# Order of work in a two-layer hybrid trunk on one core: scores of attention pairs issued earlier, norm steps of an expert tile placed later in its units

## The chip, the core and the metric

One core of a Trainium2 chip runs the whole program. The metric is device time in microseconds. The engines are TensorE (PE, and PEld for its weight loads), VectorE (DVE), ScalarE (ACT), GpSimd (POOL) and SyncE (SP); DMAs are issued by SP and POOL. TensorE's clock was granted at 2.4 GHz for most of the span and at 1.2 GHz in short stretches; its mean over the span is 0.971 of full speed.

## What is computed

Two layers over 512 latent and 256 context tokens of width 1024. The reference, cut to what matters here:

```python
for l in range(DEPTH):                                   # DEPTH = 2
    need_ctx = l < DEPTH - 1
    ...                                                  # shift, scale and gate from the condition
    yx, yc = _hybrid_mixer(ux, uc, w_in[l], ..., need_ctx)
    x = _layer_norm(DEEPNORM_ALPHA * x + g1 * yx, ln1_w[l], ln1_b[l])
    fx = _peer(x * (1.0 + sc2) + sh2, peer_wq[l], peer_keys[l], peer_up[l], peer_down[l])
    x = _layer_norm(DEEPNORM_ALPHA * x + g2 * fx, ln2_w[l], ln2_b[l])
    ...                                                  # the same for ctx if need_ctx

# mixer: 4 mLSTM heads (normed per head, times sigmoid(o)) beside 8 heads of neighbourhood attention:
s_loc = q . k_band + bias;  s_ctx = q . k_context        # 256 window keys and 256 context keys
p = softmax(concat([s_loc, s_ctx]))
out = p[:256] @ v_band + p[256:] @ v_context

# _peer, for 128 tokens and 8 heads: 16 experts of 16384 per token and head
t1, i1 = top_k(s1, 16);  t2, i2 = top_k(s2, 16)          # two half keys
top, pos = top_k(t1[:, None] + t2[None, :], 16);  g = softmax(top)
act = gelu(einsum('td,tkd->tk', u, up[eidx]))
y = einsum('tk,tkd->td', g * act, down[eidx])
```

## The kernel before

Each engine has its own hand-written program, and the engines meet only through semaphores. A layer has four stages, parted by barriers (`meet`): the input projections; the mLSTM and then the attention; the output projection with the first layer norm and the start of routing; the experts. Layer 0 works on six tiles of 128 tokens (two of context, four latent), layer 1 on the four latent ones. So there are ten expert tiles.

**mLSTM rows and attention.** For each of the four mLSTM heads, TensorE makes scores (`head_scores`, L678) and then sums (`head_sums`, L692), and VectorE turns each sum into a row (`head_rows`, L1371 to L1378). The loop has one pass more than there are heads; in the last pass only the sums and rows of the last head are left. The attention works on pairs of heads: a pair is one block of 128 queries (four window bands; in layer 0 also two blocks of context queries) and two heads. Layer 0 has 24 pairs, of which the last eight are context pairs with half as many keys; layer 1 has 16. A pair goes this way: `scores` on TensorE (L714 window keys, L716 context keys) into two of four PSUM banks; `add_bias` (L1417) and `find_max` (L1423) on VectorE; two `exponent`s on ScalarE (L1027); two times `normalise` on VectorE (L1428 reciprocal, L1429 product); two times `turn` on TensorE, the transposes of the probabilities (L733); two times `keep_probT` on ScalarE (L1019); `values` on TensorE (L745); `keep_values` on VectorE (L1440). In step p of the loop, TensorE issues the scores of pair p, the two turns of pair p-1 and the values of pair p-2. Between them stand the norms of the mLSTM tiles, one a step (`head_norm`, L1399 to L1405, and `turn_mlstm`, L753), which need one square root on ScalarE (L1006).

**Expert tiles.** A tile has eight units, one per routing head, and a unit sixteen steps k, one per expert. GpSimd gathers into a ring of eight slots (L1174): 128 rows of 8 KB, the up and the down half of one expert for each token. VectorE multiplies the up half with u and sums it (`dot`, L1571). ScalarE applies the gelu (L1081). VectorE makes a diagonal matrix of gate times gelu (`make_diag`, L1562, two buffers), and TensorE weighs the down half with it in four passes of 512 columns (`weigh`, L836, reported as four matmuls) into two PSUM banks. The end of a weighing frees the ring slot for the gather eight steps on, and the diagonal buffer for the diagonal two steps on. In step k, VectorE does dot k, then diagonal k-1, then three steps of the routing of the unit two ahead (`route`, L1493 to L1541, all of it done by k=11), then what the lists below put there; at k=14 it normalises gates (`gate_norm`, L1554 to L1556). At k=8, TensorE makes the key scores of a unit three ahead (L808). At k=11, ScalarE takes the exponential of gates (L1069), which needs another table of functions than the gelu does.

What is left of a tile when its last weighing is done is *settled* inside the next tile: `settle` has nine steps on VectorE, namely product with the gate row (L1604), residual (L1607), two halves of statistics (L1609, L1611), their aggregate (L1613), and after a square root on ScalarE (`root`, L1075) the reciprocal (L1617), the normalisation (L1619), and the two affine steps (L1621, L1623). `modulate` makes the next tile's u in two steps (L1592, L1594), `turn_u` transposes it on TensorE (L800), `keep_uT` copies that on ScalarE (L1063). Where they stand is set by hand:

```python
SETTLE_FIRST = (2, 4, 6, 8, 10)     # steps k of unit 0
SETTLE_REST = (1, 3, 5, 7)          # of unit 1
MODULATE_AT = (2, 4)                # of unit 2
SQRT_AT = 13                        # ScalarE, unit 0
```

`turn_u` stands between units 2 and 3 on TensorE, `keep_uT` between units 4 and 5 on ScalarE. At a tile's start ScalarE copies the old accumulator out (L1108). Tiles 3 and 4 of layer 0, and the second and third of layer 1, are passes of one hardware loop; the others are written out, with inner loops over equal units.

## Time and profile before

| what | us |
|---|---|
| median of three runs (4533.02 to 4533.63) | 4533.48 |
| the profiled execution | 4533.35 |
| its span, first to last instruction | 4531.2 |
| attention, layer 0 (about 466 to 585) | 119 |
| attention, layer 1 (about 3024 to 3114) | 90 |
| experts, layer 0 (about 701 to 2667, six tiles) | 1966 |
| experts, layer 1 (about 3207 to 4513, four tiles) | 1306 |
| VectorE busy in the span | 3214.8 |
| TensorE busy in the span | 3799.6 |

All times below count from the start of the span. A window view cuts the span into stretches and tells for each how long every engine was busy and what the DMAs moved. A timeline lists single instructions, or runs of equal ones, with the idle time of the engine ahead of them and what ended it. Start to start is the measure to use there, since the reported lengths of neighbouring instructions overlap a little.

### The profile page before, as it was taken

The page shows a single profiled execution, that of the slowest core. Times are in us where ns is not written, and L with a number is a line of the kernel's source. Part 1 is how long each engine was busy: PE and PEld are TensorE (multiplying, and loading weights), DVE is VectorE, ACT ScalarE, POOL GpSimd, SP SyncE. Part 2 cuts the span into 40 slices and gives each one's busy share as a digit, 9 for nine tenths or more (in the row PEclk, how much of TensorE's full clock was granted, in tenths as well). Part 3 has the DMA queues.
Part 4 walks back from the last instruction along what each step waited for, and adds up shares of the span by engine and source line. Part 5 has one row for each costly group of instructions (what it writes and reads, how often), then busy time and mean ns, then how long its engine had stood idle before and what let it go on. Part 6 is the DMA issues. An engine that isn't in the chain of part 4 may idle for free.

```text
span 4531.2 us, 46775 instructions
## 1 busy us (share of the span) xinstructions
PE 3799.6 (84%) x11600; PEld 1792.0 (40%) x11600; DVE 3214.8 (71%) x8355; ACT 805.8 (18%) x2178; POOL 1550.5 (34%) x1425
## 2 busy tenths in 40 slices
PE   7998798887888888888888869988988888788886
PEld 3435554433333333333333335455543333333332
DVE  3106757788888878888888752085888888888885
ACT  2002421111111111111111121033221111111111
POOL 1100104444444444444444410011344444444442
PEclk8998999999999999999999999989999999999999
DMA  7632128999999999999999961123799999999998
GB/s 276 218 113 63 66 112 362 421 415 396 421 418 401 422 416 394 421 402 395 422 405 413 419 241 56 54 79 122 325 421 408 402 419 421 384 417 422 398 421 336
DMA packets 243589, 1486.11 MB, mean 328 GB/s; under 512 B 24960, under 2 KB 49792, under 8 KB 72688
## 3 DMA queue, kind: packets, MB, share of 16 engines
q0 software_dynamic: 191232, 1385.58, 74.7%
q1 hardware_dynamic: 52208, 98.79, 6.3%
q8 instruction: 62, 1.02, 0.1%
q14 instruction: 87, 0.71, 0.0%
HBM read 1477.87 MB, written 2.21 MB: 327 GB/s over the span
## 4 chain that ended last, share of the span: by engine, by line
PE 37%; DVE 21%; DMA 20%; issue 16%; POOL 3%; DVEq 1%; ACT 1%; SPq 0%; POOLq 0%; ACTq 0%; PEldq 0%
DMA arena<-in_updown,arena 18%; PE psum L836 13%; PE psum L808 6%; PE psum L643 4%; PE psum L658 3%; PE psum L778 3%; DVE arena L1562 3%; DVE arena L1571 2%; POOL arena L1174 2%; PE psum L663 2%; DVE arena L1531 1%; DVE arena L1536 1%; DVE arena L1534 1%; PE psum L692 1%; PE psum L733 1%
## 5 line engine op out<-in xcount | busy, mean ns | idle before, releaser
L836 PE MATMUL psum<-arena 128*128 128x512 f32 x5120 | 2429.6, 613 | 529.9 <-DVE arena L1562 529.3
L1174 POOL DMA_INDIRECT arena<-in_updown,arena x1280 | 1460.9, 1141 | 2050.9 <-PE psum L836 1635.0
L1571 DVE CUSTOM_DVE_ANT_0 arena<-arena 128x1024 bf16<-128x1024 f32 x1280 | 1566.5, 1224 | 364.6 <-DMA arena<-in_updown,arena 322.3
L836 PEld LDWEIGHTS psum<-arena 128*128 128x128 f32 x5120 | 919.6, 191 | 1958.9 <-DVE arena L1562 1137.9
L1081 ACT ACTIVATE arena<-arena 128x1 f32<-128x1 f32 x1280 | 258.9, 203 | 2694.0 <-DVE arena L1571 2688.5
L1562 DVE TENSOR_SCALAR arena<-CN,arena 128x128 f32<-128x128 f32 x1280 | 445.3, 348 | 185.4 <-PE psum L836 156.8
L808 PE MATMUL psum<-arena 128*128 (+1 forms) x1280 | 292.2, 382 | 5.6 <-DVE arena L1468 5.6
L808 PEld LDWEIGHTS psum<-arena 128*128 128x128 f32 x1280 | 244.7, 192 | 72.3 <-issue 42.6
L1168 POOL TENSOR_TENSOR arena<-arena 128x256 f32<-128x256 f32 x64 | 49.7, 806 | 613.5 <-DMA arena<-in_bias 613.5
L643 PE MATMUL psum<-arena 128*128 128x512 f32 (+1 forms) x672 | 238.3, 511 | 2.4 <-DMA arena<-in_w_in 2.4
L643 PEld LDWEIGHTS psum<-arena 128*128 128x128 f32 x672 | 127.4, 193 | 117.9 <-issue 106.9
L658 PE MATMUL psum<-arena 128*128 128x512 f32 x352 | 154.2, 595 | 0.0
L778 PE MATMUL psum<-arena 128*128 128x512 f32 x320 | 140.8, 598 | 1.1 <-DVEq L441 1.1
L1081 ACT ACT_TABLE_LOAD x86 | 110.3, 1283 | 1.5
L1571 DVE DVE_READ_ACCUMULATOR2_ANT arena<- 128x1 f32 x1280 | 105.4, 82 | 0.0
L733 PE MATMUL psum<-CN,arena 128*128 128x128 f32 x288 | 51.4, 308 | 62.7 <-DVE arena L1429 62.5
L658 PEld LDWEIGHTS psum<-arena 128*128 128x128 f32 x352 | 66.0, 190 | 87.7 <-issue 85.2
L1069 ACT ACT_TABLE_LOAD x78 | 100.1, 1283 | 2.2
L692 PE MATMUL psum<-arena 128*128 128x129 f32 x624 | 91.8, 309 | 8.7 <-DVE arena L1360 5.4
L692 PEld LDWEIGHTS psum<-arena 128*128 128x128 f32 x624 | 84.4, 218 | 34.9 <-issue 15.5
L778 PEld LDWEIGHTS psum<-arena 128*128 128x128 f32 x320 | 61.0, 192 | 74.6 <-issue 74.4
L678 PE MATMUL psum<-arena 64*128 64x512 f32 x96 | 66.1, 796 | 27.9 <-DVE arena L1360 26.3
(195 smaller groups left out, 2569.5 us busy)
## 6 DMA issues: line engine op xcount, KB each, us to landing
arena<-in_ada_w POOLq DMA_DIRECT2D x40, 1024.0 KB, 5.5
arena<-in_updown,arena POOLq DMA_INDIRECT x1280
arena<-in_wq SPq DMA_DIRECT2D x16, 1024.0 KB, 18.3
arena<-in_w_in SPq DMA_DIRECT2D x6, 2048.0 KB, 10.1
arena<-in_w_in SPq DMA_DIRECT2D x24, 512.0 KB, 4.1
arena<-in_ada_w SPq DMA_DIRECT2D x4, 2048.0 KB, 14.3
arena<-in_bias SPq DMA_DIRECT2D x16, 512.0 KB, 3.9
arena<-in_w_out SPq DMA_DIRECT2D x2, 4096.0 KB, 12.8
```

The lines of the kernel that those rows point to most:

```text
L643: mm = e.matmul(bank[:, 0:width], wch[:, c % 3, k, :], uT[:, k, cols], start=(k == 0), stop=(k == KD - 1))
L658: mm = e.matmul(bank[:], uT[:, k, i * P:(i + 1) * P], wtok[:, s, k, :], start=(k == 0), stop=(k == KD - 1))
L692: mm = e.matmul(bank[:, d * (DV + 1):(d + 1) * (DV + 1)], WD2[h % 2][:, d, at(i, j):at(i, j) + P], vml[:, i, h, :], start=(i == src[0]), s ...
L733: mm = e.transpose(bank[:, a * P:(a + 1) * P], prob[:, n % JOB_SLOTS, a * P:(a + 1) * P], ident)
L778: mm = e.matmul(ps[2 * (m % 2) + hf][:], mixT[:, k, (t0 + m) * P:(t0 + m + 1) * P], wo[:, k, hf * 512:(hf + 1) * 512], start=(k == 0), sto ...
L808: mm = e.matmul(bank[:, 0:2 * NKEY], uTs[:, k, :], wk_heads[:, bass.ds(h, 1), :, k, :].rearrange("p a f n -> p (a f) n"), start=(k == 0), ...
L836: mm = e.matmul(ps[hf][:], diag[:, k % 2, :], ring[k % RING][:, D + hf * 512:D + (hf + 1) * 512], start=False, stop=False, skip_group_chec ...
L1069: e.activation(gate_all[:, bass.ds(slot * TOPK, TOPK)], gate_all[:, bass.ds(slot * TOPK, TOPK)], ACT.Exp).then_inc(sem("L.gexp"), 1)
L1081: e.activation(acts[:, k:k + 1], dots[:, k:k + 1], ACT.Gelu_apprx_tanh).then_inc(sem("L.act_done"), 1)
L1174: e.indirect_dma_start(ring[k % RING], None, updown, bass.IndirectOffsetOnAxis(ap=idx16[:, k:k + 1], axis=0)).then_inc(sem(f"rows{k % RING ...
L1562: e.tensor_scalar(diag[:, k % 2, :], ident, acts[:, k:k + 1], gate_all[:, bass.ds(slot * UN + k, 1)], ALU.mult, ALU.mult).then_inc(sem("L. ...
L1571: e.tensor_tensor_reduce(prod[:, k % 2, :], ring[k % RING][:, 0:D], u, 1.0, 0.0, ALU.mult, ALU.add, dots[:, k:k + 1]).then_inc(sem("L.dot_ ...
```

## The change

Attention: the scores of pairs 0 and 1 are issued ahead of the last pass of the mLSTM loop; VectorE adds the bias and finds the maximum of pair 0 between the rows of that pass; ScalarE takes its two exponents ahead of the square root. In step p, TensorE now issues the first turn of pair p-1, the scores of pair p+1, the second turn, and the values.

Expert tiles: the settling steps move to k = 10, 12, 14 of unit 0, 10 and 12 of unit 1, and 10, 11, 13, 15 of unit 2; the root to k=14 of unit 1; the modulation to k = 11 and 14 of unit 3; `turn_u` to k=6 of unit 4 and `keep_uT` to k=13 of unit 4. Unit 3 of a tile is now written out on VectorE, and units 1 and 4 on ScalarE, and unit 4 on TensorE.

```diff
-SETTLE_FIRST = (2, 4, 6, 8, 10)
-SETTLE_REST = (1, 3, 5, 7)
-MODULATE_AT = (2, 4)
-SQRT_AT = 13
+SETTLE_AT = ((10, 12, 14), (10, 12), (10, 11, 13, 15))
+MODULATE_AT = (11, 14)
+SQRT_AT = 14
+TURN_UNIT, TURN_AT, TURNED_AT = 4, 6, 13
...
+                for h in range(MLH + 1):
+                    if h == MLH:
+                        e.wait_ge(sem("L.w_ready"), MLH * NT)
+                        scores(0)
+                        scores(1)
...
                 for p in range(len(pairs) + 2):
-                    if p < len(pairs):
-                        scores(p)
                     if 1 <= p <= len(pairs):
                         turn(2 * p - 2)
+                        if p + 1 < len(pairs):
+                            scores(p + 1)
                         turn(2 * p - 1)
...
-                def unit(t, h, key_head):
+                def unit(t, h, key_head, turn=None):
 
                     un = t * PH + h
                     for k in range(TOPK):
+                        if k == TURN_AT and turn is not None:
+                            turn_u(turn)
...
+                exponent(0)
+                exponent(1)
+                e.wait_ge(sem("L.h_done"), MLH * (NT - t0))
+                e.wait_ge(sem("eps_set"), 1)
+                e.activation(rstd[:, t0 * MLH:], stat[:, t0 * MLH:, 1], ACT.Sqrt, bias=epsc[:, 0:1]).then_inc(sem("L.hsd"), 1)
...
+                        if k == TURNED_AT and turned is not None:
+                            keep_uT(turned)
...
+                        unit(t, 0, True)
+                        unit(t, 1, True, t - 1)
+                        with e.Fori(2, TURN_UNIT) as h:
                             unit(t, h, True)
-                    if more:
-                        keep_uT(t + 1)
+                        unit(t, TURN_UNIT, True, turned=turned)
...
+                        if h == MLH and x == 0:
+                            e.wait_ge(sem("L.bands_placed"), 16 * BAND_DMAS)
+                            add_bias(0)
+                        if h == MLH and x == 1:
+                            find_max(0)
...
-                        unit(t, 0, PH - 1, PH - LEAD, True, settling, SETTLE_FIRST)
-                        unit(t, 1, 0, PH - LEAD + 1, True, settling, SETTLE_REST)
-                        unit(t, 2, 1, 0, True, moving, MODULATE_AT)
+                        unit(t, 0, PH - 1, PH - LEAD, True, settling, SETTLE_AT[0])
+                        unit(t, 1, 0, PH - LEAD + 1, True, settling, SETTLE_AT[1])
+                        unit(t, 2, 1, 0, True, settling, SETTLE_AT[2])
+                        unit(t, 3, 2, 1, True, moving, MODULATE_AT)
```

The order of instructions on TensorE around the start of layer 0's attention, and in its first steps: before,

```order
L678 MATMUL psum<-arena 128x512
L692 MATMUL psum<-arena 128x129 x51
L714 MATMUL psum<-arena 128x256 x2
L716 MATMUL psum<-arena 128x256 x2
L714 MATMUL psum<-arena 128x256 x2
L716 MATMUL psum<-arena 128x256 x2
L733 MATMUL psum<-CN,arena 128x128 x8
L714 MATMUL psum<-arena 128x256 x2
L716 MATMUL psum<-arena 128x256 x2
L733 MATMUL psum<-CN,arena 128x128 x8
L745 MATMUL psum<-arena 64x128 x8
```

where L692 are the sums, L714 and L716 scores, L733 turns and L745 values. In the changed program the same are L692, L707 and L709, L737, and L749:

```order
L692 MATMUL psum<-arena 128x129 x9
L707 MATMUL psum<-arena 128x256 x2
L709 MATMUL psum<-arena 128x256 x2
L707 MATMUL psum<-arena 128x256 x2
L709 MATMUL psum<-arena 128x256 x2
L692 MATMUL psum<-arena 128x129 x42
L737 MATMUL psum<-CN,arena 128x128 x4
L707 MATMUL psum<-arena 128x256 x2
L709 MATMUL psum<-arena 128x256 x2
L737 MATMUL psum<-CN,arena 128x128 x8
L707 MATMUL psum<-arena 128x256 x2
L709 MATMUL psum<-arena 128x256 x2
```

The first two pairs' scores moved ahead of 42 matmuls of the last head's sums, and later scores moved up between the two turns (four matmuls each) of the pair before.

On VectorE, unit 0 of the second tile of layer 0, from the diagonal after dot 2: before,

```order
L1562 TENSOR_SCALAR arena<-CN,arena 128x128
L1506 MAX arena<-arena 128x8
L1508 MAX arena<-arena 128x8
L1511 MAX_INDEX arena<-arena 128x8
L1604 TENSOR_TENSOR arena<-arena 128x1024
L1571 ISA arena<-arena 128x1024
```

(L1571 is a dot, L1506 to L1511 are routing, L1604 is the first settling step), and in the changed program, in the same unit from dot 10 on, where dots are L1581, diagonals L1572, and the settling steps L1614 and L1617:

```order
L1581 ISA arena<-arena 128x1024
L1581 ISA arena 128x1
L1572 TENSOR_SCALAR arena<-CN,arena 128x128
L1614 TENSOR_TENSOR arena<-arena 128x1024
L1581 ISA arena<-arena 128x1024
L1581 ISA arena 128x1
L1572 TENSOR_SCALAR arena<-CN,arena 128x128
L1581 ISA arena<-arena 128x1024
L1581 ISA arena 128x1
L1572 TENSOR_SCALAR arena<-CN,arena 128x128
L1617 SCALAR_TENSOR_TENSOR arena<-X,arena 128x1024
```

The settling steps moved from between routing steps to a place behind the last of them, eight steps later.

## Rows read from the trace of the kernel before

**Rows 1.** The page, chain that ended last: shares of the span by line.

```profile
DMA arena<-in_updown,arena 18%; PE psum L836 13%; PE psum L808 6%; PE psum L643 4%; PE psum L658 3%; PE psum L778 3%; DVE arena L1562 3%; DVE arena L1571 2%; POOL arena L1174 2%; PE psum L663 2%; DVE arena L1531 1%; DVE arena L1536 1%; DVE arena L1534 1%; PE psum L692 1%; PE psum L733 1%
```

**Rows 2.** Windows, units 0 to 3 of layer 0's second tile: stretch, us, busy.

```profile
1028.22:1071.42 43.20, 35.44 (x88) 15.82 (x87) 36.05 (x94) 9.75 (x24) 18.05 (x16) 1.00 0.95 377
1071.42:1113.27 41.85, 33.05 (x82) 14.54 (x81) 35.99 (x94) 6.03 (x19) 20.21 (x16) 1.00 0.99 400
1113.27:1153.75 40.48, 33.23 (x82) 14.67 (x81) 34.92 (x92) 6.02 (x19) 19.17 (x16) 1.00 1.01 420
1153.75:1193.73 39.98, 34.26 (x89) 15.20 (x88) 32.78 (x89) 6.03 (x19) 18.68 (x17) 1.00 1.01 422
```

**Rows 3.** Windows, L1571 alone, units 0 to 3 of eight tiles: the sum.

```profile
sum 1320.96, DVE 629.70; mean DVE 78.71
```

**Rows 4.** Timeline of VectorE, unit 0: start, us, instruction [idle before <-releaser].

```profile
1033.60 0.35 DVE L1562 TENSOR_SCALAR arena<-CN,arena 128x128 f32<-128x128 f32 x1 [2.15 <-ACT arena L1081]
...
1037.14 1.20 DVE L1604 TENSOR_TENSOR arena<-arena 128x1024 f32<-128x1024 f32 x1
...
1043.90 1.23 DVE L1607 SCALAR_TENSOR_TENSOR arena<-X,arena 128x1024 f32<-128x1024 f32 x1
...
1050.62 0.69 DVE L1609 BATCH_NORM_STATS2 arena<-arena 128x6 f32<-128x512 f32 x1
...
1053.81 1.23 DVE L1571 CUSTOM_DVE_ANT_0 arena<-arena 128x1024 bf16<-128x1024 f32 x1
```

**Rows 5.** Timeline of VectorE, unit 1, from dot 8 to its last diagonal.

```profile
1095.66 1.23 DVE L1571 CUSTOM_DVE_ANT_0 arena<-arena 128x1024 bf16<-128x1024 f32 x1 [0.19 <-DVE X L1623]
...
1104.47 0.34 DVE L1562 TENSOR_SCALAR arena<-CN,arena 128x128 f32<-128x128 f32 x1 [3.02 <-PE psum L836]
...
1109.89 0.16 DVE L1554 TENSOR_REDUCE arena<-arena 128x1 f32<-128x16 f32 x1
...
1110.55 1.23 DVE L1571 CUSTOM_DVE_ANT_0 arena<-arena 128x1024 bf16<-128x1024 f32 x1
...
1113.06 0.35 DVE L1562 TENSOR_SCALAR arena<-CN,arena 128x128 f32<-128x128 f32 x1 [0.93 <-PE psum L836]
```

**Rows 6.** Timeline of VectorE, unit 3: dot 8, dot 0 being at the window's start.

```profile
1174.24 1.23 DVE L1571 CUSTOM_DVE_ANT_0 arena<-arena 128x1024 bf16<-128x1024 f32 x1 [0.16 <-DVE arena L1538]
```

**Rows 7.** Chain in order of time, tail of unit 2: start, us, what.

```profile
1142.95 10.31 PE psum L836 x24
```

**Rows 8.** Line L1417, what its engine waited for: us in sum, times.

```profile
  PE psum L716: 33.9, 21
```

**Rows 9.** Timeline of ScalarE, unit 0: the root and the next gelu.

```profile
1066.08 1.28 ACT L1075 ACT_TABLE_LOAD   x1
...
1068.98 0.20 ACT L1081 ACTIVATE arena<-arena 128x1 f32<-128x1 f32 x1
```

**Rows 10.** Timeline of all engines, one steady window pair of layer 0.

```profile
549.03 0.15 DVE L1428 RECIPROCAL arena<-arena 128x1 f32<-128x1 f32 x1
...
549.76 1.25 PE L733 MATMUL psum<-CN,arena 128*128 128x128 f32 x8 [1.39 <-DVE arena L1429]
...
550.46 1.19 ACT L1019 ACTIVATE arena<-psum 128x512 f32<-128x512 f32 x2 [2.20 <-PE psum L733]
...
551.97 0.70 PE L714 MATMUL psum<-arena 64*128 64x256 f32 x4
...
553.15 0.70 DVE L1417 TENSOR_TENSOR psum<-psum,arena 128x512 f32<-128x512 f32 x1 [1.52 <-PE psum L716]
```

**Rows 11.** Timeline, the first reciprocal of layer 0's attention.

```profile
473.73 0.17 DVE L1428 RECIPROCAL arena<-arena 128x1 f32<-128x1 f32 x1 [1.58 <-ACT arena L1027]
```

**Rows 12.** Timeline, reciprocals of two neighbouring context pairs.

```profile
567.12 0.17 DVE L1428 RECIPROCAL arena<-arena 128x1 f32<-128x1 f32 x1 [0.96 <-PE psum L716]
...
569.90 0.16 DVE L1428 RECIPROCAL arena<-arena 128x1 f32<-128x1 f32 x1 [0.97 <-PE psum L716]
```

**Rows 13.** Chain in order of time, at the jump back of a tile loop.

```profile
2007.63 5.63 issue
```

More of the change, by code:

```diff
@@ L694, in head_sums @@
                     mm.then_inc(sem("L.num_ready"), 1)
-                for h in range(MLH + 1):
-                    for x in range(NT):
-                        if h < MLH:
-                            head_scores(h, x)
-                        if h >= 1 and t0 + x < NT:
-                            head_sums(h - 1, t0 + x)
                 pairs, items = attention_pairs(l), turn_items(l)
@@ L717, in scores @@
                     mm.then_inc(sem("L.s_att"), 1)
+                for h in range(MLH + 1):
[3 more added lines that the diff above has]
+                        scores(1)
+                    for x in range(NT):
+                        if h < MLH:
+                            head_scores(h, x)
+                        if h >= 1 and t0 + x < NT:
+                            head_sums(h - 1, t0 + x)
                 def bank_for(item):
@@ L846, in unit, with folding_unit @@
                         weigh(un * TOPK, k)
-                def folding_unit(h):
+                def folding_unit(h, turn=None):
                     for k in range(TOPK):
+                        if k == TURN_AT and turn is not None:
+                            turn_u(turn)
                         if k in FOLD_AT:
@@ L862, in tile @@
                     if first:
-                        for h in range(3):
-                            folding_unit(h)
-                        turn_u(t + 1)
-                        for h in range(3, PH - LEAD - 1):
-                            folding_unit(h)
+                        for h in range(PH - LEAD - 1):
+                            folding_unit(h, t + 1 if h == TURN_UNIT else None)
                         e.wait_ge(sem("L.uT_ready"), t + 2)
@@ L873, in tile @@
                         return
-                    with e.Fori(0, 3) as h:
+                    with e.Fori(0, TURN_UNIT) as h:
                         unit(t, h, h + LEAD + 1)
-                    if more:
-                        turn_u(t + 1)
-                    with e.Fori(3, PH - LEAD - 1) as h:
-                        unit(t, h, h + LEAD + 1)
+                    unit(t, TURN_UNIT, TURN_UNIT + LEAD + 1, t + 1 if more else None)
                     if more:
@@ L1032, in _ @@
                         keep_probT(2 * p - 1)
-                    if p < len(pairs):
+                    if 1 <= p < len(pairs):
                         exponent(2 * p)
@@ L1087, in unit @@
                             root(settled)
+                        if k == TURNED_AT and turned is not None:
+                            keep_uT(turned)
                 def tile(t, more, first):
+                    turned = t + 1 if more else None
                     if first:
                         for h in range(PH - LEAD - 1):
-                            unit(t, h, True, None, h + LEAD + 1)
+                            unit(t, h, True, None, h + LEAD + 1, turned if h == TURN_UNIT else None)
                     else:
-                        unit(t, 0, True, t - 1)
-                        with e.Fori(1, PH - LEAD - 1) as h:
+                        unit(t, 0, True)
+                        unit(t, 1, True, t - 1)
+                        with e.Fori(2, TURN_UNIT) as h:
                             unit(t, h, True)
-                    if more:
-                        keep_uT(t + 1)
+                        unit(t, TURN_UNIT, True, turned=turned)
                     unit(t, PH - LEAD - 1, True)
@@ L1378, in head_rows, with add_bias, find_max @@
                     e.bn_aggr(stat[:, j * MLH + h, :], bns[:, 0, :]).then_inc(sem("L.h_done"), 1)
+                pairs = attention_pairs(l)
+                def add_bias(p):
+                    b, c = pairs[p]
+                    half, at = 2 * b + c // 2, 2 * (p % 2)
+                    e.wait_ge(sem("L.s_att"), p + 1)
+                    if b < NBAND:
+                        e.wait_ge(sem("L.bias_ready"), half + 1)
+                        local = psum[:, at:at + 2, 0:LOC]
+                        e.tensor_tensor(local, local, biasb[:, half % 2, 2 * (c % 2):2 * (c % 2) + 2, :], ALU.add).then_inc(sem("L.bias_used"), 1)
+                def find_max(p):
+                    at, a0 = 2 * (p % 2), 0 if pairs[p][0] < NBAND else LOC
+                    if pairs[p][0] < NBAND:
+                        e.wait_ge(sem("L.bias_used"), p + 1)
+                    e.tensor_reduce(nmax[:, at:at + 2], psum[:, at:at + 2, a0:512], AX.X, ALU.max, negate=True).then_inc(sem("L.nmax_ready"), 1)
                 for h in range(MLH + 1):
@@ L1441, in _ @@
                 for p in range(len(pairs) + 3):
-                    if p < len(pairs):
+                    if 1 <= p < len(pairs):
                         add_bias(p)
@@ L1446, in _ @@
                         normalise(2 * p - 1)
-                    if p < len(pairs):
+                    if 1 <= p < len(pairs):
                         find_max(p)
```

22 lines of the change are left out of this document (2 added, 20 removed).

## The prediction, made before the changed kernel had run

> **What bounds the kernel now.** I read the page's chain that ended last first: its largest single share, 18%, is the transfer of expert rows [rows 1]. Then I cut one expert tile into its eight units (one unit is one head: 16 gathers, 16 dots, 16 weighings) [rows 2]. A gather brings 128 rows of 8 KB, 1.049 MB; sixteen at the 422 GB/s of the fourth window take 39.8 us, and that window lasts 39.98. The first three are 43.20, 41.85 and 40.48 us long and move 377, 400 and 420 GB/s. So the tile is bound by transfers except in its first units, and the excess there is what this change can win. The same four units of all eight tiles that settle a predecessor last 1320.96 us in sum [rows 3]; 64 gathers at 422 GB/s are 159.0 us, eight times that 1272. The ceiling of the expert part is 49 us.
>
> Why are those units long? The timeline of VectorE gives a clean split at dot 8, where the key scores stand on TensorE. Unit 0: dot 8 starts at 1053.81, 25.54 us after dot 0 at 1028.27 (the window's start and 0.05) [rows 2, 4]; unit 1: at 1095.66, 24.19 after its dot 0 at 1071.47 [rows 2, 5]; unit 3, without settling: at 1174.24, 20.44 after 1153.80 [rows 2, 6]. Call this the front. The rest, the tail, is 17.66 in both unit 0 and unit 1 (1113.32 less 1095.66). In the tail VectorE waits for TensorE: 3.02 us before one diagonal and 0.93 before the last [rows 5], since a diagonal has two buffers and 24 matmuls, six weighings, take 10.31 us, 1.72 each [rows 7]. In the front nobody waits for rows; VectorE itself is the engine that is late, and each settling step there lengthens the unit by all of its time: 1.20, 1.23 and 0.69 us in unit 0 [rows 4].
>
> Attention is a ring of waits instead: 21 times VectorE waits for scores, 33.9 us in sum [rows 8].
>
> **The change, expert tiles.** Sizes and count of the settling steps stay; their places move. Unit 0: three steps leave the front (3.12 us plus their links, 3.2 by comparing dot spacings), so the front is about 22.35. The stall of 2.15 at dot 1 [rows 4] is the copy of the old accumulator on ScalarE and stays. Now the tail. The product at k=10 falls into the 3.02 wait: nothing. The residual step at k=12 comes after it. There a weighing lasts 1.72 and VectorE's dot and diagonal leave 0.23 of it, so VectorE is 1.02 late; TensorE needs the diagonal only 1.3 after VectorE can start it, so it does not notice. At k=14 the gate's three small operations (0.65, from 1109.89 to the dot at 1110.55 [rows 5]) and 0.69 of statistics follow: TensorE loses 0.5 and the next dot starts 0.5 late. Unit 0: 22.35 + 17.66 + 0.5 = 40.5.
>
> Unit 1: the front is clean, 20.44; the tail takes 0.69 in the long wait and 0.2 behind it. 20.4 + 17.7 = 38.1, under the 39.8 that the rows need, so 39.8. Unit 2: clean front 20.4; its tail gets 0.9 at k=11, 1.25 at k=13 and 1.4 with a link at k=15, the last after everything else: 0.7, then 1.5, then with the gate 2.0, then 3.4 late, of which the 0.93 wait takes some, and about 2.05 is left. 20.4 + 17.7 + 2.05 = 40.15. Unit 3 receives the modulation, 1.2 at k=11 and 1.2 at k=14: 1.1 late, 39.2, again under 39.8. Sum: 40.5 + 39.8 + 40.15 + 39.8 = 160.2; I add 0.4 because the windows without settling in this tile are up to 0.2 longer than the bytes ask for: 160.6. Eight tiles: 1285 against 1320.96, a gain of **36 us**. Lower bound of the gain: the steps in the long wait stay free and every later one costs its time in full. Then unit 0 is 22.35 + 17.66 + 1.9 = 41.9, unit 2 20.4 + 17.7 + 3.6 = 41.7, unit 3 40.5, with unit 1 and the 0.4 together 164.3: a gain of 0.8 a tile, 7 us. Upper bound: the ceiling of 49. I take 36 and not the middle, because each slack comes from rows of the very tail in which the step will stand.
>
> The transposes of the next u move to k=6 of unit 4, before the key scores. TensorE has 1 us idle per step in a front (2.7 us of VectorE work against 1.72), the eight transposes take about that, and by dot 8 the delay is gone: nothing, or 1 us a tile if the cover fails. ScalarE's copy of them lands behind gelu 13 of the same unit, ahead of a wait that it had to meet anyway. The first tile of each layer has no settling; its modulation leaves the front of unit 2: 1 us gained for both.
>
> The root moves to k=14 of unit 1, where gelu 15 stands behind it. From its first table load at 1066.08 to the next gelu at 1068.98 there are 2.9 us [rows 9]. Gelu 15 follows gelu 14 by a spacing of 1.72 and the gate's 0.65, 2.4 us, and the diagonal that uses it then still waits 0.93 for TensorE [rows 5]: 3.3 are there, so nothing is lost. What hides the root is that wait; without it, 0.6 us. The page "ScalarE: Activation LUTs" of the Trainium skill (What ACT_TABLE_LOAD costs) has a switch of tables as a load of about 1283 ns and a drain of about 1380, 2.66 us in all; by that figure the root would take 5.6 us and the diagonal would be 2.3 late. The rows show the loads without such a drain, so the sum goes by the rows.
>
> **Attention.** For a steady window pair the ring goes: reciprocal 549.03, first turn of the probabilities on TensorE 549.76, their copy on ScalarE 550.46, values, scores from 551.97 to 553.10, bias at 553.15 after a wait of 1.52 [rows 10], and 0.6 later the next reciprocal. That is 4.73 a pair, with values and scores both in it. In the new order the scores stand between the two turns. The bias no longer waits for them, but the second turn does, and the exponent stands behind the copy of the second turn: 0.73, half of the 1.25 of the turns, 1.15 of scores, 0.70 from turn to copy, 0.5 for a copy before the next operation can start, and 0.8 from an exponent to its reciprocal make 4.5. So only 0.25 is won, for fourteen pairs that wait 1.52: 3.5 us. The other seven waits are 33.9 less 21.3, 12.6; four of them, behind the last head norms, fall to 1.27 each, so 7.5 goes. The eight context pairs have a shorter ring, 2.78 from 567.12 to 569.90 [rows 12]. The same six terms, with half the elements in turn, copy and exponent, are about 0.6 + 0.3 + 0.65 + 0.5 + 0.35 + 0.6 = 3.0, **0.2 longer**, 1.7 lost. At the start of each layer's attention VectorE waits 1.58 for the first exponent, behind a table load [rows 11]; that goes, twice. Against it two pairs of scores, about 2 us of TensorE, stand ahead of the last head's sums, and VectorE, which does these rows next, sees 1.3 of that in the first layer; idle gaps between its last rows take up the bias and maximum. I take 3 for both layers (from -1 to 4). Sum: 3.5 + 7.5 - 1.7 + 3 = **12 us**, between 4 and 18.
>
> 36 + 1 + 12 = 49 from 4533.35, the profiled execution's own time (its span of 4531.2 and 2.15 around it, which no edit touches); the median of the runs is 4533.48, 0.13 more. 4484.35 and 4484.5: **4485 us.**
>
> **The rivals.** (a) The tail steps behind the long wait cost in full, the bound above: 7 + 1 + 12 from 4533, 4513. For it: the lateness is a sum of slacks of 0.2 to 1.3 us, read from one tile. Against: a diagonal needs no more than 0.35 of a 1.72 weighing. (b) The expert part reaches its ceiling, since eight ring slots can lend a slow unit time that a faster one repays: 49 + 1 + 12, 4471. (c) Attention wins nothing, because the ring through the second turn is as long as the old one (0.25 is a difference of two sums of six terms) while the tiles gain: 4497. (d) The root does hold gelu 15 in eight tiles, by as much again as the two loads cost (2.6 less the slack of 0.4, 2.2 us, 18 in all): 4503. Against it: ScalarE's rows follow one another without a gap. The Trainium skill's page named above comes to that time too. (e) Slower: code. VectorE's tile body grows by one unrolled unit. Where a tile loop jumps back, the chain holds 5.63 us of "issue" [rows 13], and as much once more in the second layer. If a longer body made such a stop at each of ten tiles, that is 56 us: 4485 + 56 = 4541. It decides from nine such stops. Against it: straight tiles and the inner loops show none. (f) The moves change nothing that can be measured: 4533.
>
> **How the numbers follow.** Forecast 0.57, range 4475 to 4499; (a) 0.14, (b) 0.10, (c) 0.09, (d) 0.04, (e) 0.03, (f) 0.03. The range takes in (a) to (d) with a few microseconds on each side, 4466 to 4514; outside are (e), (f) and a sum of misses. A measurement of this kernel can tell about 0.2%, 9 us, from no change: faster 0.93, within 0.04, slower 0.03.
>
> **What would show it.** In the changed profile: dot 8 of unit 0 about 22.4 us after dot 0 and of unit 1 about 20.4; the first four units near 160.6 us and over 415 GB/s; unit 2 the longest beside unit 0; no wait of VectorE for ScalarE at the end of unit 1; steady window pairs 4.5 apart and context pairs near 3.0; no wait of VectorE for scores beyond the second pair. Wrong would be: units 0 to 3 above 163 us, a gap of several microseconds at tile starts, or pairs that stay at 4.7.

## The result, and the profile after

| | before | changed |
|---|---|---|
| median, us | 4533.56 (4 runs, 4533.02 to 4536.90) | 4513.60 (4 runs, 4510.56 to 4515.06) |
| ratio, 95% interval | | 0.9952 (0.9939 to 0.9965) |
| profiled execution / its span, us | 4533.35 / 4531.2 | 4510.56 / 4508.8 |

The gain is 20 us by the medians, 22.4 by the two spans; 49 were forecast. I split the 22.4 at the first and last dots of each layer's experts. From the first dot to the last is 1960.5 and 1303.4 us before, and after:

```profile
693.10:2645.90 1952.80, 1634.91 (x4022) 710.63 (x4023) 1603.62 (x4249) 317.42 (x960) 842.69 (x762) 1.00 1.00 413
3185.70:4487.80 1302.10, 1091.34 (x2710) 478.31 (x2711) 1059.46 (x2802) 211.35 (x642) 558.17 (x504) 0.99 1.00 412
```

That is 7.7 and 1.3, **9 us from the expert tiles**, where 37 were forecast. The other **13.4 us** came from outside: the first expert dot is at 693.1 instead of 700.8 (7.7), and from the last dot of layer 0 to the first of layer 1 there are 539.8 instead of 545.5 (5.7). Attention was forecast at 12.

The second tile of layer 0 again, all eight units (these answer to [rows 2]):

```profile
1022.17:1062.47 40.30, 35.03 (x87) 15.48 (x86) 35.20 (x92) 6.89 (x21) 17.76 (x16) 1.00 1.00 404
1062.47:1103.48 41.01, 34.43 (x82) 14.60 (x83) 33.58 (x92) 8.89 (x22) 17.75 (x18) 1.00 1.01 422
1103.48:1145.05 41.57, 34.40 (x83) 14.56 (x81) 35.73 (x94) 6.03 (x19) 18.66 (x17) 1.00 1.01 422
1145.05:1184.94 39.89, 32.58 (x79) 14.03 (x79) 35.07 (x92) 6.02 (x19) 17.40 (x17) 1.00 1.01 411
1184.94:1225.78 40.84, 34.61 (x89) 15.23 (x88) 32.91 (x89) 7.08 (x21) 16.81 (x16) 1.00 1.01 412
1225.78:1265.51 39.73, 33.16 (x81) 14.37 (x80) 32.72 (x89) 6.03 (x19) 18.40 (x17) 1.00 1.00 412
1265.51:1306.32 40.81, 33.69 (x81) 14.29 (x80) 32.90 (x89) 6.03 (x19) 16.61 (x17) 1.00 1.01 422
1306.32:1346.67 40.35, 33.90 (x82) 14.64 (x81) 33.62 (x90) 6.03 (x19) 18.26 (x17) 1.00 1.00 411
```

Unit 0 shrank as forecast, from 43.20 to 40.30. Unit 1 shrank only from 41.85 to 41.01, not to 39.8, and unit 2 grew from 40.48 to 41.57, where 40.15 was forecast. Unit 4, which has no settling, grew from 39.82 to 40.84. The DMA share, 0.95 in unit 0 before, is now 1.00, and 1.00 or 1.01 in every other unit. Over the eight settling tiles, units 0 to 3 last 1303.48 us in the row that answers to [rows 3]:

```profile
sum 1303.48, DVE 630.81; mean DVE 78.85
```

That is 17.5 gained, not 36. From dot to dot, the means of these four units went from 42.80, 42.12, 40.27 and 39.93 to 40.14, 40.63, 41.68 and 40.48. By the starts of the dots, units 4 to 7 of these tiles gave back 6.9 (1295.1 to 1302.0), and the two first tiles lost 1.6 (650.3 to 651.8). Where it stuck is seen on VectorE, at dots 11 and 12 of unit 1, once a row is late:

```profile
1090.23 1.23 DVE L1581 CUSTOM_DVE_ANT_0 arena<-arena 128x1024 bf16<-128x1024 f32 x1 [0.51 <-DMA arena<-in_updown,arena]
...
1092.61 0.35 DVE L1572 TENSOR_SCALAR arena<-CN,arena 128x128 f32<-128x128 f32 x1 [1.15 <-PE psum L840]
1093.57 1.23 DVE L1581 CUSTOM_DVE_ANT_0 arena<-arena 128x1024 bf16<-128x1024 f32 x1 [0.61 <-DMA arena<-in_updown,arena]
...
1096.07 1.22 DVE L1581 CUSTOM_DVE_ANT_0 arena<-arena 128x1024 bf16<-128x1024 f32 x1 [0.89 <-DMA arena<-in_updown,arena]
...
1098.56 1.23 DVE L1581 CUSTOM_DVE_ANT_0 arena<-arena 128x1024 bf16<-128x1024 f32 x1 [1.00 <-DMA arena<-in_updown,arena]
```

VectorE now waits for rows. They arrive 2.50 and 2.49 us apart (1093.57, 1096.07, 1098.56), but 3.34 apart at one point (1090.23 to 1093.57). By the landing times of the trace those gathers are 2.49 and 3.45 apart: a **stop of 0.96 us**. Just before it, the view of DMA queues of 1091.4 to 1091.7 shows one packet that is no row (packets, MB, share of 16 engines):

```profile
q0 software_dynamic: 14, 0.11, 91.3%
q14 instruction: 1, 0.01, 6.8%
```

It is a fetch of 8 KB of instructions. In the expert stages of this kernel 67 gathers land 3.3 to 3.6 us behind the one before; 62 of them are among the first three landings behind such a fetch, nearly all 1.5 to 3.6 us after its start. Seen from the fetches, 63 of the 81 in these stages have such a stop among the next three landings and 14 have none. The stopped gathers were not issued late: each of the 67 had been issued at least 4.2 us before the gather ahead of it landed (the one that landed at 1093.55 was issued at 1079.94). And nothing is caught up: the four landings behind a stop take 9.94 us, as anywhere else. The pages count these fetches over the whole program, 87 before and 102 after (first line before, second after):

```profile
q14 instruction: 87, 0.71, 0.0%
```

```profile
q14 instruction: 102, 0.83, 0.0%
```

So the new theory, **rows and code**: once VectorE is quick enough, a tile is bound by its rows at 2.49 us a gather, and by 0.96 us for most fetches of code that fall among them; writing unit 3 of VectorE out straight added fetches. Its rival is the prediction's (a), tail steps that cost in full, whose 4513 is the very time measured.

Attention shows what was forecast for its ring (these answer to [rows 10] and [rows 12]):

```profile
541.21 0.16 DVE L1438 RECIPROCAL arena<-arena 128x1 f32<-128x1 f32 x1 [1.09 <-ACT arena L1025]
...
542.53 0.70 PE L707 MATMUL psum<-arena 64*128 64x256 f32 x4
...
543.60 0.66 PE L737 MATMUL psum<-CN,arena 128*128 128x128 f32 x4
543.81 0.69 DVE L1395 TENSOR_TENSOR psum<-psum,arena 128x512 f32<-128x512 f32 x1
544.29 0.60 ACT L1017 ACTIVATE arena<-psum 128x512 f32<-128x512 f32 x1 [1.05 <-PE psum L737]
544.78 0.68 ACT L1025 ACTIVATE arena<-psum,arena 128x512 f32<-128x512 f32 x1
...
545.59 0.16 DVE L1438 RECIPROCAL arena<-arena 128x1 f32<-128x1 f32 x1 [1.09 <-ACT arena L1025]
...
565.52 0.16 DVE L1438 RECIPROCAL arena<-arena 128x1 f32<-128x1 f32 x1 [1.22 <-ACT arena L1025]
...
568.54 0.16 DVE L1438 RECIPROCAL arena<-arena 128x1 f32<-128x1 f32 x1 [1.21 <-ACT arena L1025]
```

A steady window pair is 545.59 less 541.21, 4.38 us (before 4.73, forecast 4.5). The bias at 543.81 waits for no scores; the wait is now for the exponent, behind the copy of the second turn. A context pair is 3.02 (before 2.78, forecast 3.0).

### The profile page after: what moved, and what is told of

It reads as the page before. It is cut to its first block, busy times and chain, and to the rows that moved or that the text cites. A ratio compares the mean times of both kernels' runs of the same rounds, so it can differ in the third digit from the quotient of the medians.

```text
span 4508.8 us, 46149 instructions
## 1 busy us (share of the span) xinstructions
PE 3795.1 (84%) x11600; PEld 1777.1 (39%) x11600; DVE 3211.2 (71%) x8355; ACT 805.7 (18%) x2178; POOL 1504.9 (33%) x1425
## 4 chain that ended last, share of the span: by engine, by line
PE 36%; DMA 26%; DVE 17%; issue 16%; POOL 3%; ACT 1%; DVEq 1%; SPq 0%; POOLq 0%; ACTq 0%; PEldq 0%
DMA arena<-in_updown,arena 25%; PE psum L840 12%; PE psum L812 5%; PE psum L643 4%; PE psum L658 3%; PE psum L782 3%; POOL arena L1181 3%; DVE arena L1572 2%; PE psum L663 2%; DVE arena L1581 2%; DVE arena L1541 1%; DVE arena L1546 1%; PE psum L737 1%; DVE arena L1544 1%; PE psum L591 1%
## 5 line engine op out<-in xcount | busy, mean ns | idle before, releaser
L1181 POOL DMA_INDIRECT arena<-in_updown,arena x1280 | 1416.3, 1106 | 2084.6 <-PE psum L840 1684.5
L1581 DVE CUSTOM_DVE_ANT_0 arena<-arena 128x1024 bf16<-128x1024 f32 x1280 | 1567.6, 1225 | 428.1 <-DMA arena<-in_updown,arena 392.5
L1572 DVE TENSOR_SCALAR arena<-CN,arena 128x128 f32<-128x128 f32 x1280 | 446.5, 349 | 121.5 <-PE psum L840 98.3
L1085 ACT ACT_TABLE_LOAD x86 | 110.3, 1283 | 1.5
L1581 DVE DVE_READ_ACCUMULATOR2_ANT arena<- 128x1 f32 x1280 | 105.6, 83 | 0.0
L1073 ACT ACT_TABLE_LOAD x78 | 100.1, 1283 | 2.4 <-issue 0.3
L737 PE MATMUL psum<-CN,arena 128*128 128x128 f32 x288 | 52.6, 304 | 53.0 <-DVE arena L1439 52.8
L692 PEld LDWEIGHTS psum<-arena 128*128 128x128 f32 x624 | 84.1, 217 | 30.6 <-issue 16.1
L692 PE MATMUL psum<-arena 128*128 128x129 f32 x624 | 91.6, 308 | 3.1 <-DVE arena L1385 1.9
```

What stands on the lines that cost most here:

```text
L692: mm = e.matmul(bank[:, d * (DV + 1):(d + 1) * (DV + 1)], WD2[h % 2][:, d, at(i, j):at(i, j) + P], vml[:, i, h, :], start=(i == src[0]), s ...
L737: mm = e.transpose(bank[:, a * P:(a + 1) * P], prob[:, n % JOB_SLOTS, a * P:(a + 1) * P], ident)
L1073: e.activation(gate_all[:, bass.ds(slot * TOPK, TOPK)], gate_all[:, bass.ds(slot * TOPK, TOPK)], ACT.Exp).then_inc(sem("L.gexp"), 1)
L1085: e.activation(acts[:, k:k + 1], dots[:, k:k + 1], ACT.Gelu_apprx_tanh).then_inc(sem("L.act_done"), 1)
L1181: e.indirect_dma_start(ring[k % RING], None, updown, bass.IndirectOffsetOnAxis(ap=idx16[:, k:k + 1], axis=0)).then_inc(sem(f"rows{k % RING ...
L1572: e.tensor_scalar(diag[:, k % 2, :], ident, acts[:, k:k + 1], gate_all[:, bass.ds(slot * UN + k, 1)], ALU.mult, ALU.mult).then_inc(sem("L. ...
```

## The experiments

Twelve kernels, in three batches of four (in the order att_only, tile_only, thin, straight; one_loop, three_straight, two_straight, exp_first; the rest), compared with 20, 9 and 21 runs of the kernel before (medians 4535.83, 4535.65 and 4535.80). The changed kernel was not run again there, and the kernel before was some 2 us slower than in the result above; so differences to the changed kernel by medians can be about 2 us off. The intervals are 4 to 7 us to either side. Fetches are those of 8 KB on queue 14 over the whole program, by the page. "Experts" is from first to last dot of both layers, in the profiled run; "stops" are the landings there that come 3.3 to 3.6 us behind the one before. The kernel before's own trace gives no landing times; att_only and ring_only have the same tiles.

| kernel | median, us | ratio (95%) | fetches | experts, us | stops |
|---|---|---|---|---|---|
| before | | | 87 | 3263.8 | |
| changed | 4513.60 | 0.9952 (0.9939 to 0.9965) | 102 | 3254.8 | 67 |
| att_only | 4523.22 | 0.9972 (0.9961 to 0.9983) | 87 | 3263.8 | 40 |
| tile_only | 4525.35 | 0.9979 (0.9970 to 0.9988) | 101 | 3255.1 | 65 |
| thin | 4499.60 | 0.9927 (0.9913 to 0.9940) | 101 | 3252.3 | 65 |
| straight | 4524.57 | 0.9974 (0.9964 to 0.9985) | 116 | 3265.0 | 82 |
| one_loop | 4499.95 | 0.9924 (0.9910 to 0.9937) | 92 | 3241.3 | 54 |
| three_straight | 4494.36 | 0.9903 (0.9888 to 0.9919) | 82 | 3233.8 | 46 |
| two_straight | 4479.42 | 0.9873 (0.9857 to 0.9888) | 72 | 3223.9 | 37 |
| exp_first | 4485.22 | 0.9891 (0.9876 to 0.9906) | 101 | 3253.6 | 65 |
| before_loop | 4529.04 | 0.9989 (0.9980 to 0.9998) | 80 | 3252.7 | 35 |
| ring_only | 4526.21 | 0.9974 (0.9965 to 0.9983) | 87 | 3262.2 | 32 |
| both | 4455.75 | 0.9823 (0.9809 to 0.9836) | 72 | 3223.1 | |
| both_act | 4457.41 | 0.9826 (0.9813 to 0.9840) | 70 | | |

**att_only and tile_only** take one half of the change each.

> The attention part of the change alone, on the expert tiles of the kernel before. If the two parts add up and the two profiles are read rightly (the first expert dot comes 7.7 us earlier in layer 0 and the stretch from the last dot of layer 0 to the first of layer 1 is 5.7 us shorter), this gains 13 us: about 4520. If attention wins nothing (rival c) it stays at 4533, and the 20 us come from the tiles.

> The expert part of the change alone, attention as before. From the two profiles the expert stages last 7.7 and 1.3 us less: a gain of 9, about 4524. The prediction's own term of 37 us would give 4496.

Measured: 12.6 and 10.5 us under their runs of before. Within the intervals the halves add up to the whole of 20; the tiles are worth some 10, not 37.

**thin** cuts settling and modulation to 8 columns. It leaves out most of that work, so its output is wrong; it only tells what the work costs:

```diff
-lc.link(e.tensor_tensor(ysb, ysb, g2r, ALU.mult))
+lc.link(e.tensor_tensor(y8, y8, g2r[:, 0:8], ALU.mult))
...
-e.bn_stats(lns2[:, 0, :], ysb[:, 0:512])
+e.bn_stats(lns2[:, 0, :], ysb[:, 0:8])
```

> The changed kernel with every wide operation of settling and modulation cut to its first 8 columns: the same instructions, waits and code, but some 10 us less VectorE work in each of the eight settling tiles. The output is not the reference's: most columns of a finished tile stay unnormalised and u stays that of the first tile. Theory of rows and code: in the changed kernel the rows come every 2.49 us and once per unit 0.96 later, just after a fetch of 8 KB of instructions; VectorE's lateness is covered by rows on the way. Then units 1 to 3 stay at 40.7 or so, a whole tile at 323.5, and about 8 us at most are gained: 4505. Rival a (tail steps cost in full): units 1 to 3 fall to 39.8 and unit 0 by 1 to 2, some 4 us a tile: 4480.

The first four units of the second tile, and the sum over eight tiles:

```profile
1022.53:1062.64 40.11, 35.21 (x88) 15.85 (x87) 32.91 (x92) 6.89 (x21) 17.98 (x16) 1.00 1.00 404
1062.64:1103.48 40.84, 33.95 (x82) 14.40 (x81) 33.10 (x92) 8.89 (x22) 17.56 (x17) 1.00 1.01 421
1103.48:1144.24 40.76, 33.60 (x81) 14.37 (x80) 33.37 (x94) 6.03 (x19) 17.40 (x17) 1.00 1.01 418
1144.24:1184.96 40.72, 33.31 (x81) 14.37 (x80) 33.30 (x91) 6.03 (x19) 18.36 (x17) 1.00 1.01 411
```

```profile
sum 1300.79, DVE 631.21; mean DVE 78.90
```

VectorE is busy 132.7 us in these units, 6.9 less than in the changed kernel, and they last 162.4 instead of 162.8. Over eight tiles 2.7 us are gained. Units 1 to 3 stay at 40.7 to 40.8 with nothing in their tails. Over the eight tiles unit 2 has a mean of 41.68 in the changed kernel and 40.82 here, but unit 3 has 40.48 and 41.36: what the tail steps add to one unit, the next gives back. Rival (a) falls: in the changed kernel the tail steps cost next to nothing, since rows on the way cover VectorE's lateness. The median is 14 us under the changed kernel's, where 8 at most were expected; by the spans 12.1, of which 2.5 lie in the experts and the rest mostly at each layer's end, where the last tile is settled with nothing beside it.

**straight** writes out VectorE's last four units:

```diff
-with e.Fori(4, PH - LEAD) as h:
+for h in range(4, PH - LEAD):
...
-with e.Fori(PH - LEAD, PH) as h:
+for h in range(PH - LEAD, PH):
```

> The changed kernel with units 4 to 7 of VectorE's tile written out straight where there were two loops of two: the same work, more code. Theory of rows and code: each unit written out brings a fetch of its own, two more a tile at 0.96 us each, ten tiles: 19 us longer, about 4532, units 5 and 7 at 40.7 where they were 39.8. Rival a, or anything that reads only the engines: no difference, 4513.

Units 4 to 7 of the second tile:

```profile
1187.22:1227.94 40.72, 35.11 (x90) 15.50 (x90) 32.90 (x90) 7.08 (x21) 16.15 (x17) 1.00 1.01 420
1227.94:1268.97 41.03, 33.92 (x82) 14.53 (x81) 32.66 (x89) 6.03 (x19) 17.95 (x17) 1.00 1.00 407
1268.97:1309.69 40.72, 33.88 (x83) 14.62 (x82) 32.86 (x89) 6.03 (x19) 17.82 (x17) 1.00 1.00 409
1309.69:1349.86 40.17, 33.94 (x80) 14.92 (x79) 33.46 (x90) 6.03 (x19) 19.28 (x16) 0.96 1.01 414
```

Unit 5 went from 39.73 to 41.03 with no instruction more. Fourteen fetches and 15 stops more, experts 10.2 us longer. The page's count answers for the fetches:

```profile
q14 instruction: 116, 0.94, 0.1%
```

Only VectorE's code grew, so at least these fetches are VectorE's. My 19 us was too much: there are 1.4 new fetches a tile, not 2, and each new one cost 0.73. Unit 7 did not go to 40.7 in this tile (40.17 here, 40.35 in the changed kernel): its stop ends at 1309.72, where its window begins, and falls to unit 6. The four units together last 162.64 against 161.73, 0.91 more, and hold three stops against two.

**one_loop** goes the other way:

```diff
+if more:
+    with e.Fori(4, PH) as h:
+        unit(t, h, h - 1, h - LEAD, True, iter(()), ())
+else:
     with e.Fori(4, PH - LEAD) as h:
...
```

> The changed kernel with VectorE's two loops over units 4, 5 and 6, 7 made one loop in every tile but a layer's last: the same instructions run, less code. Theory of rows and code: the fetch at unit 6 goes, 0.96 us in each of eight tiles: 8 us less than the changed kernel, about 4505, with unit 6 at 39.8 where it was 40.7. If fetches and the late landings only coincide: no difference, 4513.

Ten fetches fewer than the changed kernel, 13 stops fewer, experts 13.5 us shorter. Unit 6 of the second tile:

```profile
1261.88:1301.75 39.87, 33.34 (x81) 14.46 (x80) 33.04 (x89) 6.03 (x19) 17.62 (x16) 1.00 1.01 421
```

It was 40.81. The gain is larger than the 8 forecast, in part because more fetches went than eight; ten at 0.96 are 9.6 of the 13.5, and the rest is not explained.

**three_straight and two_straight** pack the same steps into fewer written-out units, with one loop of VectorE behind them; in two_straight ScalarE's unit 1 goes back into its loop too:

```diff
-SETTLE_AT = ((10, 12, 14), (10, 12), (10, 11, 13, 15))
+SETTLE_AT = ((10, 12, 14), (1, 3, 10, 11, 12), (10, 12, 14))     # three_straight, modulation last
+SETTLE_AT = ((9, 10, 11, 12, 13), (1, 3, 10, 11, 12, 14))        # two_straight
-SQRT_AT = 14
+SQRT_AT = 6                                                      # three_straight; 14 of unit 0 in two_straight
```

> The changed kernel with modulation moved from unit 3 into the tail of unit 2 and settling closed up (statistics, root and two normalising steps in unit 1), so that units 3 to 7 are one loop of VectorE. Theory of rows and code: two fetches fewer a tile, 1.9 us, and the 2.4 us of modulation in unit 2 are covered by rows on the way: 15 to 17 us less than the changed kernel, about 4497. Rival a (tail steps cost in full): unit 2 grows by 2.4 us less what unit 3 gives back, no gain or a loss: 4513 to 4525.

> As before it, but settling and modulation all stand in units 0 and 1, and units 2 to 7 are one loop of VectorE. Theory of rows and code: three fetches fewer, 2.9 us a tile; units 0 and 1 carry 10 us of VectorE steps, of which the key scores' wait and up to 5 us of rows on the way cover most: about 4490. If the cover ends sooner, units 0 and 1 grow again as they did in the kernel before and 5 us a tile are lost: 4530.

The first four units of two_straight's second tile:

```profile
1022.03:1062.59 40.56, 35.66 (x89) 16.08 (x88) 35.94 (x94) 9.75 (x24) 16.19 (x17) 1.00 1.01 421
1062.59:1103.93 41.34, 33.01 (x80) 13.98 (x79) 38.27 (x96) 6.03 (x19) 17.80 (x17) 1.00 1.01 420
1103.93:1143.60 39.67, 34.02 (x82) 14.56 (x81) 32.77 (x89) 6.03 (x19) 18.11 (x17) 1.00 1.01 418
1143.60:1183.34 39.74, 33.32 (x81) 14.45 (x80) 33.06 (x89) 6.02 (x19) 17.62 (x16) 1.00 1.01 412
```

19 and 34 us under the changed kernel (16 and 23 were expected): the same steps in fuller tails cost nothing that shows. VectorE is busy 38.27 of unit 1's 41.34 us and ends it late; units 2 and 3 run at 39.7 all the same, though unit 2, the loop's first pass, still has a fetch in most tiles: the rows landed meanwhile give the lateness back. Compared with the changed kernel the experts lose 30.9 us and 30 stops. Over straight, changed, one_loop, three_straight and two_straight (82, 67, 54, 46, 37 stops) they last 3265.0, 3254.8, 3241.3, 3233.8 and 3223.9 us, 41.1 us for 45 stops: 0.91 each on average, 0.7 to 1.1 from one version to the next.

**before_loop** merges VectorE's two loops in the kernel before, as one_loop does in the changed one.

> The kernel before with VectorE's loops over units 3 to 5 and 6, 7 made one. Theory of rows and code: the fetches of units 0 to 2 are hidden there behind VectorE's own lateness, but the one at unit 6 stands among rows that bind, so 0.96 us goes in each of eight tiles, 8 us: about 4526. If fetches cost only where settling crowds the tail, as in the changed kernel: no difference, 4534.

Seven fetches fewer, 6.8 us by the medians (8 were expected), 11.1 in the experts: the gain can be had in the kernel before too. Its stops say little: 35, against 40 and 32 in two profiles of unchanged tiles.

**ring_only** changes TensorE's order in the kernel before:

```diff
-if p < len(pairs):
-    scores(p)
+if p == 0:
+    scores(0)
+    scores(1)
 if 1 <= p <= len(pairs):
     turn(2 * p - 2)
+    if p + 1 < len(pairs):
+        scores(p + 1)
     turn(2 * p - 1)
```

> The kernel before with TensorE's order of scores alone changed: those of pairs 0 and 1 at the start of the pair loop, those of pair p+1 between the two turns of pair p-1. The first pair's bias, maximum and exponents and the root stay where they were. The prediction's terms for this part are 3.5, 7.5 and -1.7, 9.3 us: about 4524. If the first pair's move makes the whole gain of attention (13 us), this stays at 4533; steady window pairs are then still 4.7 apart.

9.6 us by the medians, with steady window pairs of 4.38: most of attention's gain is the ring. The 3 us between this and att_only are smaller than the intervals.

**exp_first** puts ScalarE's exponents of pair p ahead of its copies for pair p-1:

```diff
+if 1 <= p < len(pairs):
+    exponent(2 * p)
+    exponent(2 * p + 1)
 if p >= 1:
     keep_probT(2 * p - 2)
     keep_probT(2 * p - 1)
-if 1 <= p < len(pairs):
-    exponent(2 * p)
-    exponent(2 * p + 1)
```

> The changed kernel with ScalarE's exponents of a pair ahead of its copies of the previous pair's transposed probabilities. By the changed profile a steady window pair is 4.38 us and its ring goes through the second turn, its copy and the exponent behind it; with the exponent ahead of the copies the ring is reciprocal, two normalisings, maximum and exponent, about 3.3, and VectorE's own work of 3.3 to 3.6 takes over. That gives 0.8 us a pair, 15 to 20 us in two layers: about 4496. If the second turn is not in the ring, nothing changes: 4513.

28 us under the changed kernel. VectorE's reciprocals at the start of three window pairs and of two context pairs:

```profile
530.10 0.16 DVE L1438 RECIPROCAL arena<-arena 128x1 f32<-128x1 f32 x1
...
533.72 0.15 DVE L1438 RECIPROCAL arena<-arena 128x1 f32<-128x1 f32 x1
...
537.05 0.15 DVE L1438 RECIPROCAL arena<-arena 128x1 f32<-128x1 f32 x1
...
545.49 0.16 DVE L1438 RECIPROCAL arena<-arena 128x1 f32<-128x1 f32 x1 [0.71 <-PE psum L709]
...
547.89 0.16 DVE L1438 RECIPROCAL arena<-arena 128x1 f32<-128x1 f32 x1 [0.59 <-PE psum L709]
```

Window pairs are 3.62 and 3.33 apart with no wait ahead of the reciprocals, and VectorE is busy 6.36 of these 6.95 us, so its own work makes most of the ring now. Context pairs are 2.4 apart, the last of them 2.31 (3.02 in the changed kernel). I had counted on 15 to 20 us; the context pairs gained too.

**both** joins two_straight and exp_first; **both_act** also takes ScalarE's unit 5 into its last loop.

> The kernel with settling and modulation in units 0 and 1 and one loop behind them, and with ScalarE's exponents ahead of its copies. The two gains lie in stages that don't overlap (34 and 28 us under the changed kernel's 4513.6 in the runs that had one of them), so they should add up: about 4451. If the second only shifts a wait into the other's stage: 4465 or more.

> The same with ScalarE's unit 5 taken into the loop of units 6 and 7, in every tile but a layer's last. If ScalarE's code is fetched over the same queue as VectorE's, one fetch a tile may go, up to 8 us: 4443. If only VectorE's code comes that way, or ScalarE's short unit brings no fetch of its own, it is as without: 4451.

80 us under the kernel before, 58 under the changed one. The two gains by themselves were 34 and 28, so they add up but for some 5 us, which lies within the intervals, and this version beats both. ScalarE's loop brought nothing (the intervals lie on each other, two fetches fewer).

## Why the prediction was right or wrong

**Unit 0: right.** In the second tile the front was 22.42 (dot 8 at 1044.64, dot 0 at 1022.22) against 22.35, the stall of 2.15 stayed, the unit 40.30 against 40.5.

**Units 1 and 2: this is the step that failed.** I put a unit whose VectorE is quick enough at the 39.8 us of sixteen gathers at 422 GB/s, the rate of the fourth window, and called 49 us the ceiling. Those 39.8 are not what rows cost in such a unit: with a stop it is 40.7 (thin, units 1 to 3). Nor did the fourth window show that its rows were free of stops. In att_only the same unit lasts 39.83 us with a stop inside (the landing at 1174.0): VectorE took up its first dot 0.93 us after the row had landed and its last ones right behind theirs, so the unit looks shorter than its rows took. (VectorE alone would have been quick enough: unit 3's front, 1145.10 to 1165.33, is 20.23, and unit 1's 21.28 holds 1.09 of waiting for rows.) The sum of 160.2 took nothing for that. The same tile's units 6 and 7 before had shown it:

```profile
1273.33:1314.05 40.72, 33.62 (x81) 14.29 (x80) 32.79 (x89) 6.03 (x19) 16.43 (x17) 1.00 1.01 422
1314.05:1354.37 40.32, 33.91 (x82) 14.64 (x81) 33.66 (x90) 6.03 (x19) 18.20 (x17) 1.00 1.01 413
```

They have no settling and are 0.9 and 0.5 us over 39.8, not "up to 0.2", and the rate column reads 422 beside the longest of them; the 0.4 I added was a residue without a cause. In the kernel before the fetches were there too, 11, 10 and 8 in units 0, 1 and 2 of the eight tiles, but mostly behind VectorE's lateness: in att_only units 1 to 3 hold 26 fetches and 12 stops, in the changed kernel 28 and 29. Taking the cover away showed them. That and the new fetches raise the stops from 40 to 67, 27 at 0.96, 26 us: 37 less 26 are 11, and 9 were measured. This is a rough balance over all units, not a sum by unit. The sign that I had set for being wrong, units 0 to 3 above 163 us, stood too high to catch it: the mean of the eight tiles is 162.9.

**Unit 4: wrong, with another cause than the one considered.** I asked only whether the transposes have cover. Now that unit 3 is written out, VectorE's loop begins at unit 4; the unit has 10 fetches in eight tiles instead of 1, and 8 stops. TensorE's and ScalarE's unit 4 are written out too, but they still are in three_straight, where VectorE's loop begins at unit 3, and there unit 4 has 2 fetches and no stop.

**Tail steps: late as reckoned, and without effect.** In the trace VectorE takes up dot 12 of unit 2 1.15 us after its row landed, and unit 3's first dot 0.84 after; thin shows what this is worth: with 6.9 us less of VectorE's work in these units of the second tile, the eight tiles gained 0.3 us each.

**Rival (a)** has the right number and the wrong mechanism. **(e)** came nearest in kind: it priced longer code, but as a stop of VectorE at the jump back, and that did not multiply. **(b)** did not happen, as units 0 to 3 gained 17.5 us and not 49, though rows that run ahead do lend time to a slow unit (two_straight). **(c)** and **(f)** fell with att_only and the result's interval. **(d)** did not happen either. ScalarE after gelu 14 of unit 1:

```profile
1100.05 1.28 ACT L1079 ACT_TABLE_LOAD   x1
1101.34 0.29 ACT L1079 ACTIVATE arena<-arena,epsc 128x1 f32<-128x1 f32 x1
1101.65 1.28 ACT L1085 ACT_TABLE_LOAD   x1
1102.95 0.20 ACT L1085 ACTIVATE arena<-arena 128x1 f32<-128x1 f32 x1
```

2.90 us, as counted, each function right behind its load. Only the cover was misjudged a little: the diagonal waited 0.47 for gelu 15 instead of not at all, which the rows hid. The Trainium skill's "ScalarE: Activation LUTs" (What ACT_TABLE_LOAD costs) has a drain of 1380 ns with each switch; the load of 1283 ns agrees with this trace, the drain does not show, and the diagonal is not 2.3 us late.

**Attention: right in sum, 13.4 against 12, in part by luck.** Window pairs 4.38 against 4.5, context pairs 3.02 against 3.0, all pairs together 10.3 us (106.9 to 101.6 and 79.9 to 74.9 from first to last reciprocal) against 9.3. The start gave 0.5 against 3: layer 0's first reciprocal came 1.3 us sooner (472.41 less 473.73 [rows 11]), layer 1's, counted from the end of its expert stage, 0.8 later. There the scores that now stand ahead run at the lower granted clock, behind a wait of TensorE of 3.31 us (timeline, all engines):

```profile
2999.39 1.23 PE L707 MATMUL psum<-arena 64*128 64x256 f32 x4 [3.31 <-DVE arena L1367]
```

The window from 2999 to 3003 (its third last column is the granted clock):

```profile
2999.00:3003.00 4.00, 3.60 (x16) 2.54 (x16) 0.34 (x1) 0.00 (x0) 0.00 (x0) 0.50 0.02 4
```

A granted clock of 0.50 is 1.2 GHz. But the kernel before has such a stretch at the same place: its window from 3014 to 3018 reads 0.50 too, behind a wait of 3.22 us, and there the last head's sums run in it. So the clock is no loss of the change by itself, and what made the 0.8 us is not shown. The other 2.7 us turned up between the last pairs and the first dots, where I had nothing, and no run tells their cause; they made up for the 2.5 that the start fell short.

## What to carry to other kernels

Where rows stream without a gap, compute that is taken out of the way stops paying at the rate of the stream with everything else that uses it, so read the floor from many steady windows, explain each that is longer than the bytes ask for, and look at the landings and not only at the length of a window. Code is part of that traffic: in this kernel two bodies more, written out straight, brought 1.4 fetches at each passing, and packing the same steps into fewer such bodies, with a loop for the rest, was worth 34 us more where moving them alone was worth 10. In a ring of waits, look for the operation that needs nothing from the step it stands behind; the exponents did not need the copies, and that was worth more than the scores' new place.

## What the runs showed of the hardware

A fetch of 8 KB, whose own packet takes 0.33 us in the trace, mostly delays the landing of a gather of 1.05 MB by 0.96 us (63 of 81 fetches in the changed kernel), and a stop costs the stage 0.91 on average where rows bind. Why three times the packet's length, I can't say; no run here tells. That the fetches make the stops rests on four versions of the changed kernel whose VectorE ran the same steps from more or less code: fetches, stops and time moved together. The fetches of 16 KB on queue 8 show no such stop: of the 24 in the changed kernel's expert stages, 14 were followed by three landings 2.4 to 2.6 us apart, four more had an 8 KB fetch between them and the stop, and the other six mostly fell where a layer's first tile is uneven anyway. The Trainium skill's "Runtime: NRT & Kernel Launch" (Instruction fetch mechanics) calls a block's fetch mostly hidden, and gives the fetch behind a taken branch as a reason to unroll. Neither decides here: the jump back of a tile loop stops VectorE for 5.69 us in the changed kernel too (below), with one fetch of 8 KB starting inside that gap, at 2000.53, but inner loops show no such stop; and the written-out code's fetches are not hidden where rows keep the DMA share at 1.00: the looped versions won. Whether VectorE waits for that one fetch is not shown by any run.

```profile
2002.71 0.69 DVE L1640 COPY arena<-arena 128x1024 f32<-128x1024 f32 x1 [5.69 <-issue]
```
